# Weight and output slabs interleaved with the attention of the head pairs, in a hybrid encoder step on 8 cores

## The chip, the cores and the metric
The kernel is one program on all 8 cores of one Trainium2 chip, written engine by engine: TensorE (PE in the profile), VectorE (DVE), ScalarE (ACT), GpSimd (POOL) and SyncE (SP, which issues the transfers). Each engine has its own instruction list and works through it strictly in order; semaphores tie the lists together. The metric is the device time of the slowest core in microseconds.

## The reference
One layer of a streaming encoder, for a prompt of 2048 frames and for 8 running streams of 16 new frames each with 1024 cached frames. All inputs are float32.

```python
h = rmsnorm(x, norm_g)
proj = jnp.einsum('btd,de->bte', h, w_in)          # 1024 -> 3592 columns
pu, pg, q, k, v, ag, fl, cb, cc, cx, cgate = jnp.split(proj, ...)
# pool branch: trailing means of pu over 2, 4, 8, 16 frames, minus pu, times pool_w, times silu(pg)
# attention branch, 8 heads of 64, causal, after rmsnorm of q and k per head:
s = einsum(q, K) * scale + Fq - Fk                 # F: cumulative sum of log_sigmoid(fl + b_f)
o = softmax(s) @ V;   b = o * silu(ag)
# conv branch: c = cb * conv3(cc * cx) * silu(cgate)
x_out = x + concat([a, b, c]) @ w_out              # 1024 x 1024
```

The outputs are also the new keys, values, log forget gates and branch states.

## The kernel before
Each core takes 256 of the 2048 prompt rows as queries (32 of every 256, so that causal work is even) and one stream of 16 rows, 272 columns in all; slabs that need a halo have 400. Every core computes keys and values of all 2048 frames in a first stage (until about 233 us). Products of projections are made to full precision from three passes: each operand is split into a high part (rounded by ScalarE) and a low part (the rest, by VectorE), in `three`, lines 1236 to 1238.

The second stage has one written order, `second_stage`, which every engine's `do` follows and of which it takes its own part. It works on *slabs*: 28 blocks of 128 x 1024 values, 20 of them columns of w_in (q, pu, pg, ag, cc, cx, cb, cg) and 8 of the cache (ck keys, cv values), then 8 of w_out. For a slab, SyncE loads it into a ring buffer (`load_slab`, line 520 for the ring's waits), `split` makes the high part on ScalarE (line 748) and the low part on VectorE (line 951), `slab` multiplies it on TensorE into bank 0 or 1 and ScalarE or VectorE evicts it: q is copied, the gates ag, pg and cg go through Silu, cx and cb are taken by VectorE with the short convolution (lines 1022 to 1038). The table `AFTER` says which other steps come behind which slab: norms of q and own keys, the forget sums, the pool branch, the stream's attention over the cache (`sample_q`, `sample_scores`, `sample_turn`, `sample_values`, `sample_out`). The ring has five buffers and a slab is split four ahead of its use.

Then the prompt's attention goes over four pairs of heads. `PAIR_STEPS` is the order of one turn: the steps marked 0 finish pair p, those marked 1 make the scores of pair p+1. A pair has four key blocks. Its scores are eight *fills* (line 1448, with the mask added at 1450), each of two tiles for both heads, evicted into a buffer t of SBUF with scale and forget bias (ScalarE line 878, VectorE line 997). VectorE gathers the block maxima (`block_max`, lines 1007 to 1009) and merges them (`maxima`, line 1185). Then TensorE turns them (`turn`, line 1460), VectorE reduces (1191), TensorE spreads them over the partitions (`spread`, 1283), VectorE subtracts them block by block (`shift`, 1198), ScalarE takes exp (859), TensorE multiplies by the values (`outputs`, 1498), VectorE sums the blocks (`sum`, `sums`, 1207), and the inverse of the sums is spread (`inverse` 1477, `sums_spread` 1485) and multiplied with gate and outputs (`rescale`, `mix`, 1222). In pair 0 the two heads of a fill are evicted by the two engines; in later pairs fills 0 and 1 are shared and ScalarE takes the rest. The scores of pair 0 begin behind slab 25 and mostly follow the last slab. The products of the first five output slabs over the first seven of eight inner blocks are begun within pair 3 (`out_begun`); the last inner block follows when pair 3 is mixed, then the remaining three slabs whole, and each result is added to x and stored (1045).

```python
("turn", 0), ("scores", 1, 0, 0), ("spread", 0), ("out_begun", 0), ("scores", 1, 0, 1), ("shift", 0, 0),
("exp", 0, 0), ("block_max", 1, 0), ("shift", 0, 1), ("exp", 0, 1), ("scores", 1, 1, 0), ("out_begun", 1),
```

Of the kernel before, what the change touches and what calls it, by code (L numbers as in the profile page):

```python
# [62 lines left out]
WEIGHTS = ([("q", p) for p in range(4)] + [(n, j) for j in range(2) for n in ("pu", "pg")]  # L63
           + [("ag", p) for p in range(4)]
           + [(n, j) for j in range(2) for n in ("cc", "cx", "cb", "cg")])
SLABS = WEIGHTS[:12] + [("ck", p) for p in range(4)] + WEIGHTS[12:16] + [("cv", i) for i in range(4)] + WEIGHTS[16:]
CACHED = ("ck", "cv")
RING = 5
# [14 lines left out]
    ("turn", 0), ("scores", 1, 0, 0), ("spread", 0), ("out_begun", 0), ("scores", 1, 0, 1), ("shift", 0, 0),  # L83
    ("exp", 0, 0), ("block_max", 1, 0), ("shift", 0, 1), ("exp", 0, 1), ("scores", 1, 1, 0), ("out_begun", 1),
    ("shift", 0, 2), ("exp", 0, 2), ("sum", 0, 0), ("outputs", 0, 0), ("scores", 1, 1, 1), ("shift", 0, 3),
    ("exp", 0, 3), ("sum", 0, 1), ("block_max", 1, 1), ("out_begun", 2), ("outputs", 0, 1), ("scores", 1, 2, 0),
    ("sum", 0, 2), ("outputs", 0, 2), ("scores", 1, 2, 1), ("sum", 0, 3), ("sums", 0), ("outputs", 0, 3),
    ("block_max", 1, 2), ("out_begun", 3), ("scores", 1, 3, 0), ("inverse", 0), ("sums_spread", 0), ("out_begun", 4),
    ("scores", 1, 3, 1), ("rescale", 0), ("mix", 0), ("block_max", 1, 3), ("maxima", 1), ("mix_split", 0),
]  # L90
FILLS = 8
DVE_FILLS = (0, 1)


OUT_BANKS = 5

TWO_BANKS = 4
# [20 lines left out]
def slab_bank(s):  # L118
    return slab_turn(s) % 2 if s < NS else (0, 1, 2, 3, 5)[(s - NS) % OUT_BANKS]
# [10 lines left out]
def slab_no(kind, j):  # L130
    return SLABS.index((kind, j))
# [21 lines left out]
def encoder_layer(nc, xg0, xg, xe, xr, wk, wv, ws, wo, gain, gq, gk, bf, order, mask, smask, inv_cnt, inv_w,  # L153
                  pool_w, scale_p, conv_w, ck, cv, clf, past_u, past_z,
                  y_out, k_out, v_out, vs_out, lf_out, lfs_out, u_out, us_out, z_out, zs_out):
    with ExitStack() as ctx:
# [87 lines left out]
        H_AT, RING_END = W0 + 76320, 23104  # L244
        S0 = W0
        slab_at = [(S0 + 8192 * b, S0 + 8192 * b + 4096) for b in range(RING - 1)]
        slab_at += [(H_AT + RING_END, H_AT + RING_END + 4096)]

        slab_at += slab_at[0:NOUT // 2]
        slab_at += [(KRAW + 4096 * m, KRAW + 16384 + 4096 * m) for m in range(NOUT // 2)]  # L250
# [3 lines left out]
        MX = S0 + 8192 * (RING - 1)  # L254
# [24 lines left out]
        H0 = FO + 4256
        assert H0 == H_AT and H0 % 32 == 0  # L280
# [27 lines left out]
        T_AT = (H0, ER)  # L308
        t = [at(T_AT[b], f"t{b}", [P, 2, TW]) for b in range(2)]
        H1 = H0 + 20480  # L310
        m_b = at(H1, "m_b", [P, 2, 2, NOWN])
        s_acc = at(H1 + 4096, "s_acc", [P, 2, 2, NOWN])
        scale_o = at(H1 + 8192, "scale_o", [P, NOWN])
        assert H1 + 9216 <= FW
        mask_b = at(FO + 2048, "mask_b", [P, BT, P], BF16)
# [3 lines left out]
        maskt = at(FW + 3328, "maskt", [P, BT, P])  # L319
        x_res = at(H0, "x_res", [P, KT, OS])  # L320
        y_t = [at(H0 + 8704 + 1088 * b, f"y_t{b}", [P, OS]) for b in range(4)]
# [7 lines left out]
        slab_in = [sem(f"slab_loaded{b}") for b in range(RING + NOUT)]  # L329
# [24 lines left out]
        pooled_done, pool_mm, mix_done, mixh_done, mixl_done, conv_done = (sem("pooled_done"), sem("pool_multiplied"), sem("mixed"), sem("mixed_hi"), sem("mixed_lo"), sem("conv_inputs_read"))  # L354
# [12 lines left out]
        MIX_ORDER = (0, 1, 6, 7, 2, 3, 4, 5)  # L367

# [20 lines left out]
        def slab_cols(s):  # L389
# [10 lines left out]
                 7: [("norm", 4), ("norm", 5), ("norm", 6), ("norm", 7), ("windows", 1)],  # L400
                 8: [("sample_q", 0), ("own_keys_out", 0)],
                 9: [("pool", 0)],
                 15: [("sample_scores", 0)],
                 17: [("sample_turn", 0), ("pool", 1)],
                 21: [("heads", 0)],
                 23: [("sample_values", 0), ("conv", 0)],
                 24: [("sample_out", 0)],
                 25: [("scores", (0, 0, 0))],
                 26: [("values_room", 0), ("scores", (0, 0, 1)), ("block_max", (0, 0)), ("scores", (0, 1, 0))],
                 27: [("scores", (0, 1, 1)), ("block_max", (0, 1)), ("conv", 1)]}  # L410
        begun = {step for steps in AFTER.values() for step in steps}
        EARLY = 2

        def second_stage(do):
            do("begin", 0)
            do("split", EARLY)
            for s in range(NS):
                do("slab", s)
                if s == 0:
                    for ahead in range(EARLY + 1, RING - 1):  # L420
                        do("split", ahead)
                if s + RING - 1 < NS:
                    do("split", s + RING - 1)
                for what, n in AFTER.get(s, ()):
                    do(what, n)
            for p in range(-1, PAIRS):
                if p == PAIRS - 2:
                    for m in range(NOUT // 2):
                        do("split", NS + m)
                for what, ahead, *rest in PAIR_STEPS:  # L430
                    if what == "out_begun":
                        if p == PAIRS - 1:
                            do("out_begun", ahead)
                            if ahead < NOUT - NOUT // 2:
                                do("split", NS + NOUT // 2 + ahead)
                    elif 0 <= p + ahead < PAIRS and (what, (p + ahead, *rest)) not in begun:
                        do(what, (p + ahead, *rest))
            for m in range(NOUT):
# [31 lines left out]
        def buf(s):  # L470

            return s % RING if s < NS else RING + s - NS
# [1156 lines left out]
```

## Time and profile before

| what | value |
|---|---|
| median of three runs | 513.84 us (512.04 to 517.04) |
| profiled execution | 511.31 us, its slowest core's span 509.8 us |
| spans of the eight cores | 499.7 to 509.8 us |
| TensorE busy | 432.2 us, 85% of the span |
| VectorE, ScalarE, GpSimd busy | 261.5, 209.8, 71.9 us |
| mean granted TensorE clock | 0.903 of full speed on the slowest core |
| transfers | 37.86 MB, 74 GB/s in the mean |

The profile shows one execution on the slowest core. A busy share says how long an engine had an instruction under way; its idle time counts only where the next engine waits for it. A row of the timeline has the start in us from the span's beginning, the duration in us, the engine, the line, the operation and its output and input tiles; a bracket at the end gives the idle time before it and what ended that. A group's row has the total busy time, the mean duration in ns, and the same for idle time.

### The profile page before, as it was taken

To read this page: it belongs to the slowest core of one execution; us is meant where nothing else is said; L and a number is where in the kernel's file an instruction comes from. 1 tells how busy PE (TensorE), PEld (TensorE's weight loads), DVE (VectorE), ACT (ScalarE), POOL (GpSimd) and SP (SyncE) were. 2 spreads that over 40 slices of the span, in tenths; PEclk is the share of its full clock that TensorE was granted. 3 is DMA by queue.
4 is the path that set the end of the run, shared out by engine and by line. 5 is a ranking of instruction groups with operands and counts; after the bars stand their busy time and mean duration, and the time that the engine had idled before them with its cause. 6 is when DMAs were issued, how large, how long until landed. Compare 5 with 4: busy or idle time off the path is not lost.

```text
span 509.8 us, 9405 instructions; the slowest of 8 cores (499.7 to 509.8 us)
## 1 busy us (share of the span) xinstructions
PE 432.2 (85%) x3424; PEld 399.9 (78%) x3424; DVE 261.5 (51%) x455; ACT 209.8 (41%) x404; POOL 71.9 (14%) x85
## 2 busy tenths in 40 slices
PE   0699899999999999998999899797557584675987
PEld 0699899999999999998989889686436354454977
DVE  1926414171635141404538867454676576685752
ACT  5643351524642425224242534512365285282510
POOL 1000023111022020222338750000000000000000
PEclk9989999999999999999899989978568775685989
DMA  7930202020202020045343744702400200002002
GB/s 200 314 121 1 84 1 84 0 84 2 84 1 84 1 84 1 1 156 145 126 129 95 208 155 132 161 0 80 170 1 0 84 1 1 1 2 87 2 1 87
DMA packets 19804, 37.86 MB, mean 74 GB/s; under 512 B 4488, under 2 KB 13224, under 8 KB 19248
## 3 DMA queue, kind: packets, MB, share of 16 engines
q1 hardware_dynamic: 19760, 37.27, 23.8%
q8 instruction: 28, 0.46, 0.4%
q14 instruction: 16, 0.13, 0.1%
HBM read 34.99 MB, written 2.27 MB: 73 GB/s over the span
## 4 chain that ended last, share of the span: by engine, by line
PE 69%; DVE 14%; ACT 7%; issue 7%; DMA 2%; DVEq 1%; ACTq 0%; SPq 0%
PE banks L1236 19%; PE banks L1238 18%; PE banks L1237 18%; PE banks L1448 4%; PE banks L1291 2%; ACT t L878 2%; DVE t L1198 2%; PE banks L1283 2%; ACT t L859 1%; DVE slab_lo L951 1%; DMA slab_raw<-ws 1%; DVE m_b L1008 1%; PE banks L1498 1%; DVE s_acc L1009 1%; DVE s_acc L1008 1%
## 5 line engine op out<-in xcount | busy, mean ns | idle before, releaser
L1236 PE MATMUL banks<-x_hi,wk_hi 128*128 128x256 f32 (+1 forms) x256 | 75.8, 296 | 16.3 <-DVE wk_lo L936 16.3
L1236 PE MATMUL banks<-wv_hi,x_hi 128*128 128x260 f32 (+1 forms) x272 | 78.2, 287 | 0.0
L1238 PE MATMUL banks<-wv_hi,x_lo 128*128 128x260 f32 (+1 forms) x272 | 77.0, 283 | 0.0
L1237 PE MATMUL banks<-wv_lo,x_hi 128*128 128x260 f32 (+1 forms) x272 | 76.7, 282 | 0.0
L902 DVE TENSOR_REDUCE x_ss<-x_sq 128x256 f32<-128x1024 f32 (+1 forms) x15 | 29.5, 1970 | 86.5 <-ACT x_sq L715 86.5
L1238 PE MATMUL banks<-x_hi,wk_lo 128*128 128x256 f32 (+1 forms) x256 | 73.5, 287 | 0.0
L1237 PE MATMUL banks<-x_lo,wk_hi 128*128 128x256 f32 (+1 forms) x256 | 73.5, 287 | 0.0
L951 DVE TENSOR_TENSOR slab_lo<-slab_raw,slab_hi 128x1024 fp32r<-128x1024 f32 x36 | 44.2, 1244 | 37.5 <-ACT slab_hi L748 37.3
L878 ACT ACTIVATE t<-banks,neg_f,rk 128x192 f32<-128x192 f32 (+3 forms) x100 | 39.7, 478 | 56.5 <-PE banks L1450 56.5
L1236 PEld LDWEIGHTS banks<-x_hi,wk_hi 128*128 128x128 f32 x256 | 49.9, 195 | 16.3 <-issue 16.3
L1236 PE MATMUL banks<-e_hi,slab_hi 128*128 128x272 f32 (+1 forms) x160 | 53.4, 334 | 0.2 <-ACT ag L794 0.2
L1237 PE MATMUL banks<-e_lo,slab_hi 128*128 128x272 f32 (+1 forms) x160 | 51.6, 323 | 0.0
L1238 PE MATMUL banks<-e_hi,slab_lo 128*128 128x272 f32 (+1 forms) x160 | 51.3, 321 | 0.0
L1236 PEld LDWEIGHTS banks<-wv_hi,x_hi 128*128 128x128 f32 (+1 forms) x272 | 49.7, 183 | 0.4
L1237 PEld LDWEIGHTS banks<-wv_lo,x_hi 128*128 128x128 f32 (+1 forms) x272 | 49.7, 183 | 0.4
L1238 PEld LDWEIGHTS banks<-wv_hi,x_lo 128*128 128x128 f32 (+1 forms) x272 | 49.7, 183 | 0.4
L1237 PEld LDWEIGHTS banks<-x_lo,wk_hi 128*128 128x128 f32 x256 | 49.7, 194 | 0.0
L1238 PEld LDWEIGHTS banks<-x_hi,wk_lo 128*128 128x128 f32 x256 | 49.7, 194 | 0.0
L1448 PE MATMUL banks<-q_n,k_raw 64*128 64x256 f32 (+3 forms) x256 | 39.1, 430 | 6.1 <-DVE t L997 3.4
L723 ACT ACTIVATE k_raw<-banks 128x256 f32<-128x256 f32 x32 | 12.2, 383 | 73.7 <-PE banks L1238 73.7
L748 ACT ACTIVATE slab_hi<-slab_raw 128x1024 fp32r<-128x1024 f32 x36 | 37.3, 1055 | 12.6 <-DMA slab_raw<-ws 11.6
L1448 PEld LDWEIGHTS banks<-q_n,k_raw 64*128 64x128 f32 x256 | 25.0, 237 | 16.0 <-issue 14.7
(234 smaller groups left out, 817.4 us busy)
## 6 DMA issues: line engine op xcount, KB each, us to landing
slab_raw<-ws SPq DMA_DIRECT2D x20, 512.0 KB, 4.6
x_raw<-xg SPq DMA_DIRECT2D x7, 1024.0 KB, 5.5
slab_raw<-wo SPq DMA_DIRECT2D x8, 512.0 KB, 4.2
wv_raw<-wv SPq DMA_DIRECT2D x2, 1040.0 KB, 13.7
wk_raw<-wk SPq DMA_DIRECT2D x4, 512.0 KB, 9.7
slab_raw<-ck SPq DMA_DIRECT2D x4, 512.0 KB, 4.0
slab_raw<-cv SPq DMA_DIRECT2D x4, 512.0 KB, 3.5
e_raw<-xe SPq DMA_DIRECT2D x1, 1600.0 KB, 8.8
```

What stands on the lines that cost most here:

```text
L723: act.activation(k_raw[:, p, GROUP * g:GROUP * (g + 1)], bank[:, 0:GROUP], ACT.Copy)
L748: act.activation(slab_hi[buf(s)][:, :], slab_raw[buf(s)][:, :], ACT.Copy).then_inc(slab_h, 1)
L878: done = score_out(p, f, a, lambda out, src, h, j: act.activation(out, src, ACT.Identity, bias=neg_f[:, h // 4, j, h % 4:h % 4 + 1], scale ...
L902: dve.tensor_reduce(x_ss[:, q, 0:W], x_sq_at(g, q).rearrange("p k n -> p n k"), AX_X, ALU.add).then_inc(x_red, 1)
L951: dve.tensor_tensor(slab_lo[b][:, :], slab_raw[b][:, :], slab_hi[b][:, :].bitcast(F32), ALU.subtract).then_inc(slab_l, 1)
L1008: steps.link(dve.tensor_tensor(kept, kept, low, op))
L1198: dve.tensor_tensor(part, part, top.to_broadcast([P, 2, BT, BW[b]]), ALU.subtract).then_inc(shifted, 1)
L1236: pe.matmul(out, hi, rhi, start=first, stop=False)
L1237: pe.matmul(out, hi, rlo, start=False, stop=False)
L1238: return pe.matmul(out, lo, rhi, start=False, stop=last)
L1283: return pe.matmul(banks[:, bank, c0:c0 + rows], by_token, ident[0:rows, 0:rows], start=True, stop=True)
L1448: pe.matmul(out, k_raw[rows, p, P * j:P * j + P], q_n[rows, p, BQ * b:NOWN], start=True, stop=False)
```

## The change
The order of the second stage is rewritten, with the memory and bank layout that it needs. Nineteen of the 28 slabs stay in the slab stage (`IN_WINDOWS`), in a new order: the four q, the pool slabs, ag0, the four cached keys, cc0, cx0 and the four cached values. The eight score fills of pair 0 now come between slabs 8 and 18, through one pair of banks. The nine remaining slabs (cb0, cg0, ag1; cc1, cx1, cb1; cg1, ag2, ag3) come three by three within pairs 0, 1 and 2, at the steps `("weights", 0)`, `("weights", 1)` and `("weights", 3)`. In pair 3 these steps begin output slabs, six in all. The ring has four buffers and a slab is split two ahead; half of the output slabs use the ring too. All score evictions are ScalarE's. The gates ag are written into the mix tile, and the mix tile's splits move from their places behind each mix to the start of pair 3, with the last behind its mix. The two result stores of small states move behind slab 23.

```diff
+SLABS = [("q", 0), ("q", 1), ("q", 2), ("q", 3), ("pu", 0), ("pg", 0), ("pu", 1), ("pg", 1), ("ag", 0),
+         ("ck", 0), ("ck", 1), ("ck", 2), ("ck", 3), ("cc", 0), ("cx", 0), ("cv", 0), ("cv", 1), ("cv", 2), ("cv", 3),
+         ("cb", 0), ("cg", 0), ("ag", 1), ("cc", 1), ("cx", 1), ("cb", 1), ("cg", 1), ("ag", 2), ("ag", 3)]
-RING = 5
+RING = 4
+IN_WINDOWS = 19
 PAIR_STEPS = [
+    ("turn", 0), ("scores", 1, 0, 0), ("spread", 0), ("weights", 0), ("shift", 0, 0), ("exp", 0, 0), ("scores", 1, 0, 1),
+    ("shift", 0, 1), ("exp", 0, 1), ("outputs", 0, 0), ("block_max", 1, 0), ("scores", 1, 1, 0), ("shift", 0, 2),
+    ("exp", 0, 2), ("sum", 0, 0), ("weights", 1), ("outputs", 0, 1), ("scores", 1, 1, 1), ("shift", 0, 3),
+    ("exp", 0, 3), ("sum", 0, 1), ("block_max", 1, 1), ("scores", 1, 2, 0), ("outputs", 0, 2), ("sum", 0, 2),
+    ("weights", 2), ("scores", 1, 2, 1), ("sum", 0, 3), ("sums", 0), ("outputs", 0, 3), ("inverse", 0),
+    ("block_max", 1, 2), ("scores", 1, 3, 0), ("sums_spread", 0), ("rescale", 0), ("mix", 0), ("scores", 1, 3, 1),
+    ("weights", 3), ("block_max", 1, 3), ("maxima", 1),
 ]
+WINDOW_SLABS = ((0, 1, 3), (0, 1, 3), (0, 1, 3))
+OUT_BEGUN = {0: (0,), 1: (1, 2), 2: (3, 4), 3: (5,)}
-DVE_FILLS = (0, 1)
+DVE_FILLS = ()
...
-        EARLY = 2
+        EARLY, AHEAD = 2, 2
         def second_stage(do):
+            def weights(s):
                 do("slab", s)
+                do("split", s + AHEAD)
                 for what, n in AFTER.get(s, ()):
                     do(what, n)
+            do("begin", 0)
+            for s in range(IN_WINDOWS):
+                weights(s)
+            s = IN_WINDOWS
+            for p in range(PAIRS):
+                last = p == PAIRS - 1
+                if last:
+                    for i in range(KT - 1):
+                        do("mix_split", i)
                 for what, ahead, *rest in PAIR_STEPS:
+                    if what == "weights":
+                        if last:
+                            for m in OUT_BEGUN[ahead]:
+                                do("out_begun", m)
+                                if m + AHEAD < NOUT:
+                                    do("split", NS + m + AHEAD)
+                        elif ahead in WINDOW_SLABS[p]:
+                            weights(s)
+                            s += 1
+                    elif 0 <= p + ahead < PAIRS:
                         do(what, (p + ahead, *rest))
...
         def score_bank(p, f, a):
-            return (2, 0)[0 if p == 0 and f < TWO_BANKS else f % 2] + a
+            return (2 if p == 0 or f % 2 == 0 else 5) + a
```

## Rows read from the trace of the kernel before

**Rows 1.** The page's 40 slices: busy tenths of TensorE and its granted clock.
```profile
PE   0699899999999999998999899797557584675987
...
PEclk9989999999999999999899989978568775685989
```

**Rows 2.** Stages: us, busy us (x) of PE, PEld, DVE, ACT, POOL, then clock.
```profile
233.40:288.30 54.90, 53.33 (x434) 50.03 (x433) 32.56 (x79) 20.98 (x42) 28.47 (x39) 0.97 0.49 148
288.30:323.80 35.50, 34.37 (x183) 29.66 (x182) 24.67 (x38) 18.37 (x24) 10.95 (x15) 0.95 0.53 158
323.80:364.90 41.10, 28.28 (x196) 25.50 (x195) 21.80 (x56) 12.57 (x26) 0.00 (x0) 0.79 0.32 89
364.90:398.60 33.70, 21.11 (x188) 15.63 (x189) 21.41 (x29) 17.20 (x34) 0.00 (x0) 0.70 0.10 36
398.60:431.70 33.10, 21.87 (x188) 16.01 (x189) 21.52 (x30) 17.96 (x36) 0.00 (x0) 0.71 0.02 6
431.70:467.20 35.50, 22.58 (x189) 16.58 (x189) 25.89 (x34) 18.62 (x36) 0.00 (x0) 0.69 0.09 33
467.20:509.80 42.60, 36.71 (x284) 34.20 (x284) 21.85 (x30) 8.25 (x8) 0.00 (x0) 0.88 0.08 27
```

**Rows 3.** TensorE in time, pair 1: start us, duration us, line, tile, idle before.
```profile
401.90 1.27 PE L1283 MATMUL banks<-ident,mx 128*128 128x128 f32 x8
...
409.94 3.68 PE L1498 MATMUL banks<-t,v_raw 128*64 128x256 f32 x16 [4.69 <-ACT t L859]
...
427.34 0.67 PE L1448 MATMUL banks<-q_n,k_raw 64*128 64x64 f32 x4
...
431.71 1.09 PE L1460 MATMUL banks<-ident,m_b 128*128 128x128 f32 x4 [3.64 <-DVE m_b L1185]
```

**Rows 4.** VectorE in time, pair 1: same columns.
```profile
405.41 2.28 DVE L1198 TENSOR_TENSOR t<-t,banks 128x2048 f32<-128x2048 f32 x1
...
422.44 0.69 DVE L1207 TENSOR_TENSOR s_acc<-s_acc 128x512 f32<-128x512 f32 x1
```

**Rows 5.** ScalarE in time: table loads and one wide score eviction.
```profile
317.97 1.28 ACT L808 ACT_TABLE_LOAD   x1
...
319.26 0.40 ACT L808 ACTIVATE gate<-banks 128x272 f32<-128x272 f32 x1
...
375.48 1.28 ACT L859 ACT_TABLE_LOAD   x1 [2.26 <-DVE t L1198]
...
411.97 1.70 ACT L878 ACTIVATE t<-banks,neg_f,rk 128x192 f32<-128x192 f32 x4
```

**Rows 6.** The page's groups of a slab's split, of the score products, and the slab transfers.
```profile
L951 DVE TENSOR_TENSOR slab_lo<-slab_raw,slab_hi 128x1024 fp32r<-128x1024 f32 x36 | 44.2, 1244 | 37.5 <-ACT slab_hi L748 37.3
...
L748 ACT ACTIVATE slab_hi<-slab_raw 128x1024 fp32r<-128x1024 f32 x36 | 37.3, 1055 | 12.6 <-DMA slab_raw<-ws 11.6
...
L1448 PE MATMUL banks<-q_n,k_raw 64*128 64x256 f32 (+3 forms) x256 | 39.1, 430 | 6.1 <-DVE t L997 3.4
...
slab_raw<-ws SPq DMA_DIRECT2D x20, 512.0 KB, 4.6
```

**Rows 7.** TensorE in time: one slab at each level of the clock.
```profile
313.88 0.29 PE L1236 MATMUL banks<-e_hi,slab_hi 128*128 128x272 f32 x1
...
316.90 0.40 PE L1236 MATMUL banks<-slab_hi,pt_hi 128*128 128x512 f32 x1
...
471.10 0.57 PE L1236 MATMUL banks<-mix_hi,slab_hi 128*128 128x272 f32 x1
...
475.43 0.28 PE L1236 MATMUL banks<-mix_hi,slab_hi 128*128 128x272 f32 x1
```

**Rows 8.** VectorE in time: the new queries' split and the short convolution.
```profile
283.02 3.72 DVE L1121 TENSOR_TENSOR qs_lo<-q_n,qs_hi 64x16 fp32r<-64x16 f32 x8
...
309.76 0.42 DVE L1022 TENSOR_TENSOR z<-banks,c_in 128x256 f32<-128x256 f32 x1 [0.56 <-PE banks L1238]
...
313.46 0.16 DVE L1036 COPY zs_tail<-z_s 128x2 f32<-128x2 f32 x1
```

More of the change, by code:

```diff
@@ L82 @@
 PAIR_STEPS = [
[L83 to L89, printed above, removed]
-]
+    ("turn", 0), ("scores", 1, 0, 0), ("spread", 0), ("weights", 0), ("shift", 0, 0), ("exp", 0, 0), ("scores", 1, 0, 1),
[5 more added lines that the diff above has]
+    ("weights", 3), ("block_max", 1, 3), ("maxima", 1),
+]
+WINDOW_SLABS = ((0, 1, 3), (0, 1, 3), (0, 1, 3))
+OUT_BEGUN = {0: (0,), 1: (1, 2), 2: (3, 4), 3: (5,)}
 FILLS = 8
-DVE_FILLS = (0, 1)
-OUT_BANKS = 5
-TWO_BANKS = 4
+DVE_FILLS = ()
+OUT_PSUM = (0, 1, 2, 3, 5, 6)
+OUT_BANKS = len(OUT_PSUM)
 ARENA = 212320
@@ L405, in encoder_layer @@
[L405 to L410, printed above, removed]
+                 10: [("scores", (0, 0, 1))],
+                 11: [("block_max", (0, 0))],
+                 12: [("sample_scores", 0), ("scores", (0, 1, 0))],
@@ new lines, in encoder_layer @@
+                 13: [("scores", (0, 1, 1)), ("sample_turn", 0), ("pool", 1)],
+                 14: [("block_max", (0, 1)), ("scores", (0, 2, 0))],
+                 15: [("scores", (0, 2, 1))],
+                 16: [("block_max", (0, 2)), ("scores", (0, 3, 0))],
+                 17: [("scores", (0, 3, 1))],
+                 18: [("sample_values", 0), ("block_max", (0, 3)), ("maxima", (0,)), ("sample_out", 0)],
+                 20: [("conv", 0)],
+                 23: [("results_out", 0)],
@@ L411, in encoder_layer @@
+                 25: [("conv", 1)]}
         begun = {step for steps in AFTER.values() for step in steps}
[L412 removed]
+        EARLY, AHEAD = 2, 2
         def second_stage(do):
[L415 to L417 removed]
+            def weights(s):
                 do("slab", s)
[L419 to L423, printed above, removed]
+                do("split", s + AHEAD)
@@ L424, in second_stage @@
                 for what, n in AFTER.get(s, ()):
                     do(what, n)
[L426 to L429, printed above, removed]
-                for what, ahead, *rest in PAIR_STEPS:
[L431 to L436, printed above, removed]
+            do("begin", 0)
@@ L437, in second_stage @@
                         do(what, (p + ahead, *rest))
+            do("mix_split", KT - 1)
+            for m in range(OUT_BANKS, NOUT):
+                if m + AHEAD < NOUT:
+                    do("split", NS + m + AHEAD)
             for m in range(NOUT):
@@ L793, in do @@
                     elif kind == "ag":
-                        done = act.activation(ag[:, j, :], bank[:, 0:OS], ACT.Silu)
+                        done = act.activation(mix_raw[:, 2 + j, :], bank[:, 0:OS], ACT.Silu)
                     elif kind == "pu":
@@ L1424, in do @@
                     pe.wait_ge(order_in, 16 * 7)
+                    pe.wait_ge(f_done, 2)
                     if n:
-                        pe.wait_ge(mix_done, n)
-                    pe.matmul(banks[:, 3, 0:OS], pw[:, n, :], pooled[:, :], start=True, stop=True).then_inc(pool_mm, 1)
+                        pe.wait_ge(mix_p, n)
+                    pe.matmul(banks[:, 4, 0:OS], pw[:, n, :], pooled[:, :], start=True, stop=True).then_inc(pool_mm, 1)
                 elif what == "scores":
```

233 lines of the change are left out of this document (103 added, 130 removed).

## The prediction

> **What bounds the kernel now.** I read the page's slices first: TensorE is nearly full for two thirds of the span and then falls to 4 to 8 tenths, and its granted clock falls with it [rows 1]. The stages say the same in numbers [rows 2]. The first two, 90.4 us, are weight and cache slabs at 94 to 97% TensorE. The third, 41.1 us, holds the last four weight slabs and the scores of pair 0, and TensorE works 28.3 us of it. Pairs 0, 1 and 2 take 33.7, 33.1 and 35.5 us with TensorE busy 21 to 23 us of each, at a mean clock of 0.70, a mix of 2.4 and 1.2 GHz. No other engine is full there either: VectorE works 21.5 us of pair 1, ScalarE 18. So a pair is bound by a chain that goes round the engines. In pair 1 it runs: maxima turned and spread, spread done at 403.17, the shift of block 0 on VectorE at 405.41, exp on ScalarE, outputs of block 0 on TensorE at 409.94 after 4.69 us idle, then the later blocks and the block sums until 423.13, the inverse and the last score fills until 428.01, their eviction, block maximum and merge until the next turn at 431.71 [rows 3, 4].
>
> **What is removed.** The slab stage loses nine weight slabs (cb0, cg0, ag1 to ag3 and cc1, cx1, cb1, cg1), and the scores of pair 0 go between the cached slabs. A 272-column slab takes TensorE 3.02 us at the upper clock (313.88 to 316.90) and 4.33 us when it begins at the lower one (471.10 to 475.43) [rows 7]. Where does pair 0 now start its turn? Up to slab ag0 nothing changes. Then ag1, ag2, ag3 no longer cover the preparation of the new queries, whose VectorE half ends at 286.74 [rows 8] and which the first cached slab waits for: that slab starts at about 287.0 where it started at 288.3, so only 1.3 of those three slabs' 9 us come back. From 288.3 to 323.8 went 35.5 us [rows 2], with cb0 and cg0 in it: 35.5 - 6.3 = 29.2. The eight score fills are at most 39.1/4 = 9.8 us per pair from mixed clocks [rows 6]; I take 7, nearest the full clock. With one buffer of two banks each fill waits for the eviction of the one before, 4 x 0.43 = 1.70 us or more now that ScalarE does both heads [rows 5]; with the convolution's 3.9 us ahead of a split on VectorE [rows 8] and the last maxima, I put 7 us of holes, between 3 and 12. Turn of pair 0: 287 + 29.2 + 7 + 7 = 330, where it was 365. Saved: 35 us (30 to 39).
>
> **What is added, per pair.** Three slabs per pair enter at fixed places of every engine's order. ScalarE's part of such a window is: wait for the slab's products, evict it (0.40 us), round the high half of the slab two further on (1.06 us). VectorE's is: wait for that, subtract the low half (1.24 us) [rows 5, 6]. Everything behind in those two orders waits, and that is the point of the working, for it is the chain's own work that stands there.
> *Window 0* stands ahead of the shift. Spread to shift was 2.24 us [rows 3, 4]. Now: slab 3.02, eviction 0.40, high 1.06, low 1.24, four handovers of 0.1 = 6.1, or +3.9. In pair 0 the slab is cb0, evicted by VectorE in 0.43, so ScalarE rounds early: 3.02 + 0.43 + 1.24, +2.7, and +1.4 as the clock is low there = +4.1. In pair 1 it is cc1, 400 columns, 4.45 us (3.02 x 400/272, an estimate): +5.3.
> *Window 1* stands between the exp of block 2 and the shift of block 3. From the start of outputs 0 to the sums' end went 13.2 us [rows 3, 4]. Now: outputs 3.68, a fill 0.9, slab 3.02, a table load 1.28 [rows 5], eviction 0.40, high 1.06, low 1.24, then shift 3, two block sums, a block maximum, two sums and the merge on VectorE, 7.4 us (0.69 + 1.9 + 1.9 + 1.4 + 0.85 + 0.69, by size from the shift and the merge), handovers 0.5: 19.5, or +6.3. In pair 1 cx1 makes it 3.68 + 0.9 + 4.45 + 3.9 (convolution chain) + 1.24 + 7.4 + 0.4 = 22, +8.8.
> *Window 3* stands ahead of the last block maximum. Fill 7 to turn was 3.70 us. Now the slab at the lower clock 4.33, table 1.28, eviction 0.40, high 1.06, low 1.24, block maximum 0.85, merge 0.69, handovers: 9.8, or +6.1. In pair 1 (cb1, no ScalarE eviction) 8.0, +4.3. This slab does cover the eviction of fill 7, which is in the figure.
> *Tables.* The gates (Silu) cg0, ag1, cg1, ag2, ag3 now fall between exps, and each return to Exp costs another 1.28 us. Pair 0 had one such load and needs none at its first exp (-1.3); pairs 1 and 2 gain one each (+1.3).
> *Score evictions by ScalarE alone*: VectorE loses 2 us of work per pair, ScalarE gains it. In the chain they stand where the slab's products run, so I count nothing; if those are shorter than I think, up to 2 us a pair show.
>
> Pair 0: 4.1 + 6.3 + 6.1 - 1.3 = +15.2. Pair 1: 5.3 + 8.8 + 4.3 + 1.3 = +19.7. Pair 2: 3.9 + 0.4 (a convolution product) + 6.3 + 6.1 + 1.3 = +18.0 to a pair of 33.1, but its four output splits (2.4 us of pair 2's excess) go elsewhere: +15.6 to the 35.5 it took. Added: 50.5 us. Pair 3 swaps what comes last: seven mix splits now stand ahead of its turn (2.6 us of VectorE), six output slabs instead of five are begun, one fewer whole slab (3.0) is left: +2, of 42.6 [rows 2].
>
> **The rest.** The ring of four loads slab n+4 when n is done; a transfer lands in 4.6 us [rows 6], the two halves take 2.3, and three slabs are 9 us: hidden by weight slabs, not by the short cached ones, which is in the 7 us of holes. SyncE's result stores wait for the second convolution in pair 1, ahead of one slab load that is needed two windows later: nothing.
>
> Sum: -35 + 50.5 + 2 = +17.5 us. The profiled execution took 511.31 us (span 509.8); the median of the runs shown is 513.84, 2.5 higher. 513.8 + 17.5 = 531.
>
> **Rivals.** *TensorE's holes take the slabs (16%).* Pair 1 leaves TensorE 11.2 us free [rows 2], and three slabs are 9 to 10.5 us; at the upper clock a pair needs about 21.9 x 0.71 = 15.5 us and the slabs of TensorE. If the waits overlap work that was idle anyway, a pair grows by 4, not 17: -35 + 12 + 2 gives 493, and half-way 505. It decides from 11 us per pair down (33/3). For it: the idle shares. Against: each engine's order is fixed, and ScalarE and VectorE stand at the slab while the shift and the maximum wait.
> *The clock stays up (12%).* After 3.64 and 4.69 us of idling the turn, the first fills and outputs 0 run at the lower level: outputs 0 take 3.68 us [rows 3], up to half of it by the level. If the slabs keep 2.4 GHz, each pair saves about 5 us: 531 - 15 = 516. Against: the new holes ahead of outputs 0 and of the turn are 5 us and more. The Trainium skill, TensorE: Matmul & The Clock Gate, section "What's actually happening", has it that the lower level is the default and activity releases it; by that rule the slabs would help where they stand and not in these holes.
> *A full stop before each table load (6%).* The load at 317.97 starts with no idle time before it [rows 5]; the forecast counts 1.28. If ScalarE had first to run empty for as long again, nine loads on the path would add 11 us: 542. The Trainium skill, ScalarE: Activation LUTs, section "What ACT_TABLE_LOAD costs", gives about 1.38 us of drain with each switch; by it the sum would be some 12 us higher. The trace does not bear it out.
> *The ring starves (5%).* If a transfer took twice its 4.6 us, a round of the ring would need 9.2 + 2.3 = 11.5 us against the 9 of three slabs, 2.5 short; with four of the seven rounds short, 10 us: 541.
>
> **Chances.** Forecast 61%, itself 522 to 540. A measurement tells 1%, about 5 us, from no change. Faster: 16%, the holes. Within 1% (509 to 519): 13%. Slower: 71%. Range 507 to 543: below it lies the better half of the first rival, above it little.
>
> **What would show it.** Pair 0's turn at 325 to 335 us. Between turns 46 to 54 us. In window 0 the shift waiting on the low half of a slab, not on the spread. ACT_TABLE_LOAD thirteen times instead of five. The clock in the pairs at 0.75 or less. I would be wrong if turns lie under 44 us apart, or if the shift starts within 3 us of the spread.

## The result and the profile after

The changed kernel takes 541.2 us (median; 540.08 to 542.46), beside 513.8 us of the kernel before in the same session: ratio 1.052, 95% interval 1.043 to 1.061. It is slower by 5%. A fourth execution of the kernel before, of 536.1 us, fell into a slower state of the chip and is left out of this. The forecast was +17.5 us (+3.4%) on 513.8; measured are +27. The profiled execution took 540.08 us, its slowest core's span is 538.5.

The page's slices and the windows cut at the turns of the pairs, kernel after, in the columns of [rows 1, 2]:

```profile
PE   0699899999999999999969997658748673774897
...
PEclk9989999999999999999988887795778575755878
```

```profile
276.30:328.20 51.90, 41.65 (x235) 32.03 (x235) 34.48 (x69) 30.50 (x61) 14.45 (x26) 0.86 0.41 125
328.20:381.00 52.80, 34.61 (x261) 28.62 (x262) 24.09 (x35) 24.81 (x44) 0.00 (x0) 0.73 0.20 68
381.00:435.00 54.00, 35.97 (x261) 29.75 (x262) 26.09 (x41) 22.06 (x41) 0.00 (x0) 0.74 0.20 31
435.00:490.70 55.70, 35.05 (x260) 29.00 (x261) 23.54 (x30) 31.06 (x55) 0.00 (x0) 0.64 0.15 49
490.70:538.50 47.80, 40.34 (x284) 37.41 (x284) 26.29 (x39) 11.33 (x11) 0.00 (x0) 0.75 0.07 24
```

Pair 0 turns at 328.16 where it turned at 364.95: 36.8 us saved. The pairs then take 52.8, 54.0 and 55.7 us instead of 33.7, 33.1 and 35.5 [rows 2]: 60.3 us lost. TensorE is busy 35 us in each, 13 more than before, so of some 20 us that a pair grew, 7 are new idle time. Pair 3 takes 47.8 instead of 42.6. The balance on the spans is -36.8 + 60.3 + 5.2 = +28.7, which is 538.5 less 509.8.

The page's row of the low half's split, and what the engines waited for in pairs 0 to 2 (us in total, times, longest), kernel after:

```profile
L943 DVE TENSOR_TENSOR slab_lo<-slab_raw,slab_hi 128x1024 fp32r<-128x1024 f32 x36 | 44.3, 1239 | 82.1 <-ACT slab_hi L747 81.9
```

```profile
DVE slab_lo L943 <- ACT slab_hi L747: 46.8, 6, 9.4
...
PE banks L1488 <- ACT t L852: 24.6, 6, 8.7
...
PE banks L1464 <- DVE s_acc L1190: 16.4, 3, 6.3
PE banks L1450 <- DVE m_b L1167: 11.5, 3, 6.0
```

VectorE idled 37.5 us ahead of all 36 low halves before [rows 6], now 82.1, and 46.8 of that in six places of the pairs. How that comes about is read in window 0 of pair 1, where one has to lay three engines side by side. TensorE, ScalarE, VectorE in time, kernel after (start, duration, engine, line, tile, idle before and its releaser):

```profile
384.24 1.47 PE L1268 MATMUL banks<-ident,mx 128*128 128x128 f32 x8
385.46 0.43 PE L1221 MATMUL banks<-e_hi,slab_hi 128*128 128x400 f32 x1
...
389.74 0.34 PE L1223 MATMUL banks<-e_hi,slab_lo 128*128 128x400 f32 x1
...
398.80 3.50 PE L1488 MATMUL banks<-t,v_raw 128*64 128x256 f32 x16 [7.51 <-ACT t L852]
```

```profile
390.29 0.50 ACT L802 ACTIVATE c_in<-banks 128x400 f32<-128x400 f32 x1 [3.72 <-PE banks L1223]
390.69 1.05 ACT L747 ACTIVATE slab_hi<-slab_raw 128x1024 fp32r<-128x1024 f32 x1
```

```profile
391.84 1.23 DVE L943 TENSOR_TENSOR slab_lo<-slab_raw,slab_hi 128x1024 fp32r<-128x1024 f32 x1 [9.01 <-ACT slab_hi L747]
392.98 2.28 DVE L1178 TENSOR_TENSOR t<-t,banks 128x2048 f32<-128x2048 f32 x1
```

The maxima are spread by 385.7, and that is all the shift at 392.98 needs. But ScalarE's next instruction in its order is the eviction of the slab (390.29), whose products end at 390.3; behind it stands the high half (390.69), behind that VectorE's low half (391.84), and behind that the shift. VectorE stands still for 9.01 us ahead of that low half, and TensorE for 7.51 us ahead of the outputs of block 0. Neither half has any use for the slab just multiplied: they prepare the one two places further on (its raw data is there in time: experiment 1 rounds it before the slab's products end). ACT_TABLE_LOAD stands 13 times in the trace instead of 5.

The profiled core 7 had a mean granted clock of 0.871, core 0 one of 0.907. On core 0 the pairs take 51.0, 53.4, 55.3 and 44.9 us. So about 3 of pair 3's 47.8 us and 2 of pair 0's 52.8 go with the lower clock of core 7; pairs 1 and 2 hardly differ.

### The profile page after: what moved, and what is told of

It is laid out like the page before. It is cut to its first block, busy times and chain, and to the rows that moved or that the text cites. A ratio compares the mean times of both kernels' runs of the same rounds, so it can differ in the third digit from the quotient of the medians.

```text
span 538.5 us, 9345 instructions; the slowest of 8 cores (529.6 to 538.5 us)
## 1 busy us (share of the span) xinstructions
PE 443.9 (82%) x3424; PEld 408.2 (76%) x3424; DVE 247.3 (46%) x427; ACT 230.2 (43%) x440; POOL 67.3 (12%) x85
## 4 chain that ended last, share of the span: by engine, by line
PE 72%; DVE 12%; issue 8%; ACT 7%; DMA 1%; DVEq 0%; SPq 0%; ACTq 0%
PE banks L1221 19%; PE banks L1223 18%; PE banks L1222 18%; PE banks L1436 4%; PE banks L1488 4%; PE banks L1276 2%; DVE t L1178 2%; ACT slab_hi L747 2%; PE banks L1268 2%; ACT t L852 1%; ACT t L870 1%; PE banks L1464 1%; DMA x_raw<-xg 1%; DVE s_acc L999 1%; DVE s_acc L998 1%
## 5 line engine op out<-in xcount | busy, mean ns | idle before, releaser
L1221 PE MATMUL banks<-x_hi,wk_hi 128*128 128x256 f32 (+1 forms) x256 | 75.8, 296 | 15.9 <-DVE wk_lo L928 15.9
L943 DVE TENSOR_TENSOR slab_lo<-slab_raw,slab_hi 128x1024 fp32r<-128x1024 f32 x36 | 44.3, 1239 | 82.1 <-ACT slab_hi L747 81.9
L870 ACT ACTIVATE t<-banks,neg_f,rk 128x256 f32<-128x256 f32 (+3 forms) x128 | 51.1, 484 | 64.3 <-PE banks L1438 64.2
L1221 PEld LDWEIGHTS banks<-x_hi,wk_hi 128*128 128x128 f32 x256 | 49.9, 195 | 15.9 <-issue 15.9
L1221 PE MATMUL banks<-e_hi,slab_hi 128*128 128x272 f32 (+1 forms) x160 | 54.9, 343 | 0.0
L1488 PE MATMUL banks<-t,v_raw 128*64 128x256 f32 (+3 forms) x256 | 27.8, 373 | 26.8 <-ACT t L852 26.8
L1488 PEld LDWEIGHTS banks<-t,v_raw 128*64 128x64 f32 x256 | 18.4, 164 | 33.8 <-issue 32.5
## 6 DMA issues: line engine op xcount, KB each, us to landing
wk_raw<-wk SPq DMA_DIRECT2D x4, 512.0 KB, 10.6
```

Of the source, the lines that this page charges most:

```text
L870: done = score_out(p, f, a, lambda out, src, h, j: act.activation(out, src, ACT.Identity, bias=neg_f[:, h // 4, j, h % 4:h % 4 + 1], scale ...
L943: dve.tensor_tensor(slab_lo[b][:, :], slab_raw[b][:, :], slab_hi[b][:, :].bitcast(F32), ALU.subtract).then_inc(slab_l, 1)
L1221: pe.matmul(out, hi, rhi, start=first, stop=False)
L1488: mm = pe.matmul(banks[HD * a:HD * a + HD, 4, BQ * b:NOWN], v_raw[:, h // 4, j, vcols], cut(t[p % 2], a, b)[:, tau, :], start=(j == 0), st ...
```

## Experiments

The theory: what costs is the in-order wait of ScalarE and VectorE at each slab (the *queue*). The rivals: the table loads; the low clock in the holes; the extra TensorE work itself; a fault in the rest of the change (ring, banks, evictions on ScalarE).

**1. Same slabs in the same places, but the halves of slab n+2 ahead of the eviction of slab n (in the pairs only).**

```diff
+                if s >= IN_WINDOWS:
+                    do("split", s + AHEAD)
                 do("slab", s)
...
-                do("split", s + AHEAD)
+                if s < IN_WINDOWS:
+                    do("split", s + AHEAD)
```

> Only the order of two steps changes, for the nine slabs within the pairs: the split of the slab two further on stands ahead of the eviction of this one, not behind it. Theory of the queues (the cost of a window is what waits behind the eviction in the order of ScalarE and VectorE): VectorE's low half no longer waits for TensorE's slab. In window 0 the shift starts 3.5 to 4.5 us behind the spread instead of 7.3; in window 3 the last block maximum waits for fill 7 alone and turn follows fill 7 by 5 to 6 us instead of 8 to 11.5. Pairs 0 to 2 fall from 53 to 56 us to 40 to 46, the whole by 25 to 40 us, to about 508. Rival, the clock: TensorE's order is unchanged and the holes stay, so the time falls by 5 us at most, 536. Rival, the added TensorE work itself: no change.

Measured: 513.62 us, ratio 0.999 (0.997 to 1.001). Pairs 44.0, 46.4, 45.9, 45.0. VectorE in time, window 0 of pair 1 (its turn at 374.43, spread done at 377.35):

```profile
379.56 1.23 DVE L946 TENSOR_TENSOR slab_lo<-slab_raw,slab_hi 128x1024 fp32r<-128x1024 f32 x1 [3.71 <-ACT slab_hi L750]
380.71 3.95 DVE L1181 TENSOR_TENSOR t<-t,banks 128x2048 f32<-128x2048 f32 x2
```

Spread to shift is 3.4 us instead of 7.3. One exchange of two steps, with all the slabs, loads of tables and products left as they are, takes back 27.6 us: the whole loss against the kernel before. That is the queue, shown. Of the 60.3 us by which pairs 0 to 2 had grown it takes back 26.2; the rest of their growth is still there, and is made up for by the earlier first turn. Part of the gain comes by way of the clock, which is 0.75, 0.81 and 0.74 in these pairs instead of 0.73, 0.74 and 0.64, with less idle time to fall in. What is left between halves and shift is the high half and the low half themselves.

**2. All nine slabs ahead of the pairs again, the rest of the change kept.**

```diff
-IN_WINDOWS = 19
+IN_WINDOWS = 28
...
-WINDOW_SLABS = ((0, 1, 3), (0, 1, 3), (0, 1, 3))
+WINDOW_SLABS = ((), (), ())
```

> All 28 slabs go ahead of the pairs, none into a pair; everything else of the change stays (pair 0's scores among the slabs, ring of four, split two ahead, ScalarE alone evicting scores, six output slabs begun). Theory of the queues: the nine slabs cost 27 to 32 us where they now stand, turn 0 comes at 355 to 360 us; pairs 0 to 2 take 33 to 37 us each as before the change; 505 to 518 us in all, 511 the likeliest, so the interleaving of the slabs alone costs 25 to 35 us of the change's 27. Rival, that the ring of four, the single buffer or ScalarE's evictions cost: 525 and more, with pairs of 40 us.

Measured: 510.84 us, 0.992 (0.990 to 0.994). Its stages: nine slabs, then pairs 0 to 3:

```profile
328.20:363.70 35.50, 30.61 (x207) 30.03 (x206) 13.86 (x32) 10.88 (x14) 0.00 (x0) 0.95 0.67 137
363.70:399.80 36.10, 20.85 (x189) 15.42 (x187) 21.88 (x27) 19.91 (x40) 0.00 (x0) 0.72 0.15 53
399.80:432.50 32.70, 21.08 (x188) 15.90 (x189) 19.53 (x25) 17.32 (x36) 0.00 (x0) 0.76 0.02 6
432.50:467.20 34.70, 23.02 (x188) 17.04 (x188) 19.75 (x26) 19.36 (x44) 0.00 (x0) 0.70 0.11 34
467.20:509.20 42.00, 36.08 (x284) 33.57 (x284) 26.10 (x39) 11.07 (x12) 0.00 (x0) 0.90 0.08 27
```

The interleaving alone costs 541.2 - 510.8 = 30 us; all the rest of the change (order, ring, banks, evictions) gains 0.8%. The expectation put the turn of pair 0 at 355 to 360; it came at 363.65, because the nine slabs cost 3.9 us each at the front, DMA share 0.67, not 3.0. Interleaving therefore has 35.5 us to give, if its slabs can be had for less than 3.9 us each.

**3. The gates in the windows without Silu** (they are copied; that part of the computation is left out), so that ten of the thirteen table loads go (the expectation counted eight).

```diff
-    done = act.activation(mix_raw[:, 2 + j, :], bank[:, 0:OS], ACT.Silu)
+    done = act.activation(mix_raw[:, 2 + j, :], bank[:, 0:OS], ACT.Silu if n < IN_WINDOWS else ACT.Copy)
...
-    done = act.activation(gate[j][:, :], bank[:, 0:OS], ACT.Silu)
+    done = act.activation(gate[j][:, :], bank[:, 0:OS], ACT.Silu if n < IN_WINDOWS else ACT.Copy)
```

> The five gates that are evicted within the pairs (cg0, ag1, cg1, ag2, ag3) are copied without Silu, so that this part of the computation is left out and no table is changed within the pairs. Forecast: eight of thirteen table loads go, 1.28 us each, seven or eight of them on the chain: 8 to 10 us less, 532. Rival, a full stop ahead of each load: about 2.7 us each, 18 to 20 us less, 522. Rival, loads hidden in waits: under 3 us.

Measured: 525.78 us, 1.021 (1.017 to 1.024): 15.4 us less than the change. Pairs 49.4, 53.3, 49.3, 41.9. Nine of the loads stood in pairs 0 to 2, three, one and five of them; these pairs are 3.4, 0.7 and 6.4 us shorter, 10.6 in all or 1.2 for each load, which is what a load that costs its own 1.28 us gives. 5.9 more lie in pair 3, which held one load and ran at 0.91 here and at 0.75 there; the first turn is 1.3 later. A full stop before each load would have given about twice the 1.2, and the trace has no stop either. ScalarE in time, kernel after:

```profile
375.07 1.28 ACT L793 ACT_TABLE_LOAD   x1 [4.28 <-PE banks L1223]
376.36 0.40 ACT L793 ACTIVATE mix_raw<-banks 128x272 f32<-128x272 f32 x1
```

The 4.28 us ahead of this load are the wait for the slab; load and activation follow each other without a gap. The loads at 466.32 in this kernel and at 317.97 in the kernel before [rows 5] come behind a busy ScalarE and have no idle time before them. The Trainium skill, ScalarE: Activation LUTs, section "What ACT_TABLE_LOAD costs", gives 1283 ns for the load, which the rows confirm, and some 1.38 us of drain beside it, which no load in these rows shows.

**4. TensorE kept busy in its three holes of a pair**: 14 products of constants ahead of outputs 0, 14 ahead of the inverse, 12 ahead of the turn, into columns that nobody reads.

```diff
+            def busy(bank, c0, times):
+                for _ in range(times):
+                    pe.matmul(banks[:, bank, c0:c0 + P], ident[:, :], ident[:, :], start=True, stop=True)
...
+                    pe.wait_ge(shifted, NBLK * (n + 1))
+                    busy(7, 0, 14)
                     pe.wait_ge(sums_done, n + 1)
```

> TensorE multiplies a constant by itself into unused bank columns where it has to wait: 14 products of 128 columns ahead of the outputs of block 0, 14 ahead of the inverse, 12 ahead of the turn (4 to 8 us each time). Nothing else changes. Theory of the clock: the granted clock of the pairs rises from 0.64 to 0.74 to above 0.9, turn, first fills, spread, outputs 0, inverse and the slab in window 3 run at the upper level, and each pair gets 4 to 7 us shorter: 541 falls to 520 to 529. Theory of the queues alone: the waits lie on the other engines, the gain is under 5 us; where the fillers outlast a hole, up to 5 us are lost.

Measured: 529.09 us, 1.028 (1.026 to 1.030). Pairs 0 to 3:

```profile
329.40:374.30 44.90, 37.59 (x341) 32.79 (x341) 24.06 (x35) 24.77 (x44) 0.00 (x0) 0.92 0.20 70
374.30:428.70 54.40, 44.75 (x340) 38.87 (x341) 26.00 (x41) 22.05 (x41) 0.00 (x0) 0.85 0.13 31
428.70:480.60 51.90, 39.38 (x340) 33.91 (x340) 23.51 (x30) 30.94 (x55) 0.00 (x0) 0.86 0.16 53
480.60:527.10 46.50, 41.19 (x340) 38.58 (x340) 26.19 (x39) 11.33 (x11) 0.00 (x0) 0.94 0.07 25
```

TensorE in time, same kernel: the inverse of pairs 0, 1 and 2, with what the fillers ahead of it left idle.

```profile
362.16 1.02 PE L1473 MATMUL banks<-ones,s_acc 128*128 128x1 f32 x8 [0.19 <-DVE s_acc L1190]
...
415.92 1.02 PE L1473 MATMUL banks<-ones,s_acc 128*128 128x1 f32 x8 [3.05 <-DVE s_acc L1190]
...
465.46 1.43 PE L1473 MATMUL banks<-ones,s_acc 128*128 128x1 f32 x8 [1.77 <-DVE s_acc L1190]
```

The fillers gave back 12 us, unevenly: pair 0 fell by 7.9 us, pair 2 by 3.8, pair 1 not at all. They did not fill every hole; ahead of the outputs of block 0 they left 4.20 us idle in pair 1 and 5.66 in pair 2. So the 12 us are what these fillers gave, and what an upper level throughout would give is not shown. The queue's wait stays when the clock rises: in pair 1 the shift still starts 7.8 us behind the spread, and at 0.85 the pair still takes 54.4 us.

**5 to 7. One slab per pair, in window 0, 1 or 3 alone.** The other six go ahead of the pairs; the three that remain (cg1, ag2, ag3) are all gates, so that most of these pairs hold loads of a table (to Silu and back to Exp) that experiment 2 has not.

```diff
-IN_WINDOWS = 19
+IN_WINDOWS = 25
...
-WINDOW_SLABS = ((0, 1, 3), (0, 1, 3), (0, 1, 3))
+WINDOW_SLABS = ((0,), (0,), (0,))
```

> The change with 25 slabs ahead of the pairs and one slab in each of pairs 0, 1, 2 (cg1, ag2, ag3, all Silu), at window 0, behind the spread. Against the run with all slabs ahead (510.8): each pair grows by the wait of the shift (3.9, up to 5.3 us) and a table load (1.28), and a slab of 3.2 us leaves the front. Shift 7 us behind the spread. 518 to 524, 520. If windows hide their slab: 501.

> As before, with the one slab at window 1, between the exp of block 2 and the shift of block 3. Forecast: each pair grows by 6.3 us (slab, table, eviction, both halves, and the second table load), the front loses 3.2: outputs 0 to the sums' end 19 to 20 us instead of 14 to 15.5. 518 to 524, 521. If hidden: 501.

> As before, with the one slab at window 3, ahead of the last block maximum. Forecast 6.1 us per pair plus the load of the next exp, 1.28, less 3.2; the slab runs wholly at the lower clock (5.4 to 5.7 us in the changed kernel) which adds 1.3: turn 9.5 to 11.5 us behind fill 7. 522 to 530, 526. If hidden: 501.

| slab in window | us, ratio (interval) | pairs 0, 1, 2 | over experiment 2 |
|---|---|---|---|
| 0 | 517.83, 1.008 (1.004 to 1.012) | 44.2, 41.3, 41.0 | +8.0, +8.6, +6.3 |
| 1 | 515.25, 1.004 (1.000 to 1.008) | 41.6, 40.2, 40.5 | +5.4, +7.5, +5.8 |
| 3 | 523.61, 1.018 (1.009 to 1.028) | 43.6, 43.7, 41.6 | +7.4, +11.0, +6.9 |

A slab whose products take 3.0 us at the upper clock costs a pair 7.6, 6.2 and 8.4 us in the mean. All exceed the 3.9 us that it costs ahead of the pairs, so none of these windows pays for a gate. The margin is smaller than it looks on two counts. Taking these three slabs out of the front brought the first turn forward by 15.9, 13.8 and 13.5 us, which is 5.3, 4.6 and 4.5 each. And against experiment 2 the pairs hold four, six and five table loads more. Without them, by an estimate from 1.28 us a load, a slab would cost 5.9, 3.7 and 6.3 us, so that for a slab that is no gate window 1 would come out about even; no run has such a slab alone. The three add to 22.3 us per pair, and all three together took 19.6 (with other slabs among them): they hardly cover one another. In each kernel VectorE's wait for the high half is in the slab's window alone (25.8, 19.0 and 23.8 us for three). Window 1 is the cheapest, and still no hole that a slab fills for nothing.

**8, 9. A version of the same idea without the queue.** The halves of slab n+2 go where ScalarE and VectorE have room; the slab's eviction leaves its place behind the products and goes behind the chain's next work. In the second of the two VectorE also has its share of the score evictions back.

```diff
+    ("ahead", 0), ("turn", 0), ("scores", 1, 0, 0), ("spread", 0), ("weights", 0), ("shift", 0, 0), ("exp", 0, 0),
...
+    ("block_max", 1, 2), ("emptied", 0), ("emptied", 1), ("scores", 1, 3, 0), ("sums_spread", 0), ("rescale", 0),
+    ("mix", 0), ("ahead", 3), ("scores", 1, 3, 1), ("weights", 3), ("block_max", 1, 3), ("maxima", 1), ("emptied", 3),
...
-DVE_FILLS = ()
+DVE_FILLS = (0, 1)
```

> Within the pairs TensorE's order stays as changed; the splits and evictions of the nine slabs move in the orders of ScalarE and VectorE to where these wait anyway: the three splits to the pair's start, behind the second block sum, and ahead of the last fill; the evictions of windows 0 and 1 behind the third block maximum, that of window 3 behind the merge. The gates thus stand together, with one change of tables there and back in pairs 0 and 2: 7 loads in all instead of 13. Theory of the queues: a window then costs only TensorE's own time where it is not a hole: pairs of 35 to 39 us, turn 0 at 330, pair 3 at 42 to 45; 482 to 500 in all, 491 the likeliest. Rival, that TensorE's slabs lengthen the pair by their own length wherever they stand: 9 to 12 us per pair over x2's, 515 and more. Rival, the clock: as the halves-first run, 514.

> As the run with late evictions, and VectorE again evicts one head of fills 0 and 1, in pair 0 too. If ScalarE's evictions of fill 0 and 1 stand on the chain, each pair falls by 1 to 2 us: 3 to 6 us less than the run with late evictions. If they are hidden, or VectorE's order is the tighter one, no change or 1 to 3 us more.

Measured: 493.72 us, 0.955 (0.950 to 0.960), and 491.77 us, 0.952 (0.948 to 0.956). The second is 4.8% less than the kernel before and 9% less than the change. Not all of this is the queue: as the gates are now evicted together, seven table loads are left of thirteen, and at the 1.2 us of experiment 3 the six that went are worth about 7 us, an estimate. Pair 0 turns at 326.0, and spread to shift is 0.11 us in all pairs. Sharing the evictions gave 2 us where 3 to 6 were expected, which the intervals don't tell from nothing. Pairs 0 to 3 of the second, and its largest waits in pairs 0 to 2:

```profile
326.00:365.00 39.00, 31.07 (x261) 26.81 (x262) 26.22 (x39) 19.25 (x37) 0.00 (x0) 0.78 0.21 75
365.00:407.40 42.40, 32.21 (x262) 27.82 (x261) 27.76 (x46) 21.45 (x39) 0.00 (x0) 0.84 0.17 39
407.40:444.20 36.80, 29.11 (x261) 25.13 (x262) 25.23 (x34) 19.36 (x37) 0.00 (x0) 0.81 0.23 74
444.20:490.40 46.20, 37.09 (x285) 34.01 (x283) 26.52 (x39) 14.90 (x20) 0.00 (x0) 0.89 0.11 36
```

```profile
PE banks L1473 <- DVE s_acc L1199: 20.2, 3, 6.7
DVE slab_lo L952 <- ACT slab_hi L756: 15.5, 5, 4.7
```

A pair with three slabs takes 37 to 42 us, 2 to 10 us more than one without (experiment 2). This is what the first rival of the prediction had in mind: the holes of TensorE do take the slabs, once nobody else waits at them. The nine come at (38.96 + 42.39 + 36.80 - 103.58)/9 = 1.6 us each, 103.58 being the same three pairs of experiment 2, and 4.3 us more are lost in pair 3. Balance of the spans against experiment 2: the first turn 37.7 earlier, +14.6, +4.3, which is -18.8, and the medians differ by 19.1.

**10. The sharing of fills in the kernel of experiment 2.**

```diff
-DVE_FILLS = ()
+DVE_FILLS = (0, 1)
```

> As the run with all slabs ahead of the pairs, and VectorE again evicts one head of fills 0 and 1. Pairs 0 and 2 took 36.2 and 34.7 us there against 33.7 and 33.1 to 35.5 before the change. If ScalarE's evictions cost on the chain, 2 to 5 us less than 510.8; if not, the same within 1 us.

Measured: 512.11 us, 0.988 (0.982 to 0.994), beside 0.992 of experiment 2: no difference. Who evicts the scores is worth nothing that these runs can tell.

**11. The third slab in the hole ahead of the inverse** (built on 9), the largest wait that is left.

```diff
-    ("weights", 2), ("scores", 1, 2, 1), ("sum", 0, 3), ("sums", 0), ("outputs", 0, 3), ("inverse", 0),
+    ("weights", 2), ("scores", 1, 2, 1), ("sum", 0, 3), ("sums", 0), ("outputs", 0, 3), ("weights", 4), ("inverse", 0),
```

> As the run with late evictions and shared fills (491.8), and the third slab of each pair goes ahead of the inverse, where TensorE waited 6.7 us for the block sums; the first slab's eviction moves behind the last exp. Theory of the queues: the slab (3.0 to 4.5 us) fits into the hole, and fill 7 to turn falls from 5 to 6 us to 3.7. The clock stays up through inverse, fills 6 and 7 and the turn, 1 to 2 us more. Pairs of 34 to 37 us, 480 to 487 in all. Rival, the sums' chain is longer than it looks or the slab's banks wait: no change.

Measured: 493.53 us, 0.960 (0.953 to 0.967), no gain. The time from the last score fill to the next turn did fall in pairs 0 and 2, from 5.5, 6.1 and 4.9 us to 3.6, 6.1 and 3.6, but the sums ended later: 29.3, 31.1 and 32.1 us after the turn where it had been 28.1, 30.8 and 26.5. Pair 2 took 41.2 us for 36.8, pair 3 43.4 for 46.2. The expectation missed that the slab at its old place already covered the eviction of the last fill, and that the first slab's eviction had to be moved ahead of the block sums to free its bank. What of the two cost pair 2 its 4.4 us was not taken apart.

**12. Sixteen products of constants ahead of the inverse** (built on 9).

```diff
+                    pe.wait_ge(shifted, NBLK * (n + 1))
+                    busy(7, 0, 16)
                     pe.wait_ge(sums_done, n + 1)
```

> As the run with late evictions and shared fills (491.8), with 16 filler products of 128 columns ahead of the inverse alone, where TensorE waits 6.7 us for the block sums and then takes 5.1 to 5.7 us for the third slab at the lower clock. Theory of the clock: inverse, fill 6, sums_spread, fill 7 and that slab run at the upper level, the slab in 3.0 to 3.3 us; fill 7 to turn falls from 5 to 6 us to 3.7, the stretch from the sums' end to fill 7 from 5.5 to 4 to 4.5; 2.5 to 3.5 us per pair, 8 to 11 in all: 481 to 485. Rival, the chain runs over VectorE there and the slab is covered: under 3 us. Where the fillers outlast the hole: slower.

Measured: 497.54 us, 0.969 (0.966 to 0.971), slower than without them. TensorE in time, pair 1, kernel with the fillers: fillers, inverse, first products of the third slab.

```profile
395.07 3.84 PE L1307 MATMUL banks<-ident 128*128 128x128 f32 x32
...
401.87 1.83 PE L1479 MATMUL banks<-ones,s_acc 128*128 128x1 f32 x8 [2.96 <-DVE s_acc L1199]
...
407.10 0.59 PE L1230 MATMUL banks<-e_hi,slab_hi 128*128 128x272 f32 x1
407.49 0.43 PE L1231 MATMUL banks<-e_lo,slab_hi 128*128 128x272 f32 x1
```

They fill 3.84 us of a hole of 6.73 and leave 2.96 idle, and the slab behind begins in the same steps of 0.43 us as without them; from it to the turn go 5.5, 6.1 and 4.9 us in both kernels. Pairs 0 to 2 are unchanged (38.8, 42.4, 36.8); pair 3 is 3.5 us longer, where the fillers stand in the way of the end. The rest of the 5.8 us is not explained: the profiled core came to its first turn at 332.1 and core 1 at 328.9, but the other six at 323.5 to 325.8, where the cores of kernel 9 come at 323.6 to 326.4. What the lower clock costs kernel 9 stays open.

## Why the prediction was right or wrong

Direction, cause and order of size were right: 541.2 lies in the range of 507 to 543, near its upper end, and just above the 522 to 540 of the forecast itself. The number alone would not have told it from the two rivals at 541 and 542; the traces and experiment 3 do. Of the signs named, all came but one: the turns are 52.8, 54.0 and 55.7 us apart, the last outside the 46 to 54. The steps, with the profiled span (forecast 527.3 on the span, measured 538.5, +11):

- **Turn of pair 0** at 330: measured 328.2, by two misses that partly cancel. The first cached slab was put at 287.0 and started at 283.4, as VectorE's half of the new queries ended at 282.95 and not at 286.74 [rows 8]. From there to the turn the sum had 43.2 us, and it took 44.8; the 7 us of holes and the 7 us of fills in it were not taken apart. That its slabs were worth 35.5 us ahead of the pairs is confirmed by experiment 2.
- **Window 0**: in pair 0 the sum had 2.24 + 4.1 = 6.3; measured 4.8, as the slab took 3.5 us where 3.02 and 1.4 for the low clock were put. In pair 1 the sum had 2.24 + 5.3 = 7.5 from spread to shift; measured 7.3, in the order in which it was worked out. In pair 2 it had 6.5 with no table load; measured 7.7. **The step failed there by an omission**: cg1 is a gate, its load of 1.28 us stands in this window too (ScalarE, 443.16), and the sum counted such a load in windows 1 and 3 only.
- **Window 1**: in pair 1 22 us from outputs 0 to the sums' end; measured 22.6. In pairs 0 and 2 19.5; measured 21.1 and 20.8. **The mis-sized term is VectorE's chain**: "7.4 us" took, from the shift of block 3 (355.50) to the end of the sums (363.95), 8.45, and a product of the convolution branch of 0.4 (355.14) stands ahead of it; the fill took 1.5 us where 0.9 was put, in part at the lower level of the clock. The rise was also smaller on paper, as it was counted from pair 1's 13.2 us; pairs 0 and 2 had taken 12.0 and 12.1.
- **Window 3**: pair 1 8.0, measured 8.1. In pairs 0 and 2 9.8; measured 11.6 and 11.3. **The mis-sized term is the slab's 4.33 us**: it took 5.66 and 5.37. The row it came from [rows 7] was of a slab that began at the lower level and ended at the upper; behind the hole ahead of the inverse (up to 6.3 us, the waits above) the slab of pair 0 (369.33 to 374.99) ran at the lower level up to its last products, and this is the window of TensorE just ahead of it, busy from end to end and at 0.50, the 1.2 GHz level:

```profile
366.00:369.40 3.40, 3.40 (x33) 2.78 (x33) 2.47 (x6) 1.29 (x4) 0.00 (x0) 0.50 0.00 0
```
- **From the sums' end to the last fill** the sum had no term. It took 5.45 us in each of the three pairs, where it had been 4.1, 4.9 and 4.3: **3 us put at nothing**. Experiment 2, with no slab in the pairs, has 5.5, 5.2 and 5.5 as well, so the rest of the change brings this and not the slabs.
- **Table loads**: thirteen, as forecast. Their price in the pairs was right at 1.28 us each; the term for window 0 is missing, above.
- **Score evictions by ScalarE, "count nothing"**: right in the sum, and for another reason than given. Experiment 2 has the shift of pair 1 0.11 us behind the spread where it was 2.24 [rows 3, 4]; outputs 0 come 2 us earlier, and by the sums' end 1.4 of the 2 are given back. This is not because ScalarE evicts: in experiment 10 VectorE evicts its heads again and the shift stands as close. It is the new order, in which the second fill (`("scores", 1, 0, 1)`) comes behind the first shift. VectorE in time, pair 1, first the kernel before, then experiment 10:

```profile
404.49 1.00 DVE L997 TENSOR_SCALAR t<-banks,rk,neg_f 128x256 f32<-128x256 f32 x2 [1.21 <-PE banks L1450]
```

```profile
407.39 2.29 DVE L1178 TENSOR_TENSOR t<-t,banks 128x2048 f32<-128x2048 f32 x1 [0.71 <-PE banks L1268]
...
409.60 0.99 DVE L987 TENSOR_SCALAR t<-banks,rk,neg_f 128x256 f32<-128x256 f32 x2
```

- **Pair 3**, +2: measured +5.2, of which 2.9 go with the lower clock of that core; on core 0 the pair took 44.9, which is +2.3.
- By pair: forecast 48.9, 52.8, 51.1, 44.6; measured 52.8, 54.0, 55.7, 47.8. The misses add to +13, the turn gives 2 back.

**The rivals.** *TensorE's holes take the slabs*: false of this kernel, as the order is fixed, and it is what experiments 8 and 9 made true; 491.8 is near the 493 worked out for that case. *The clock stays up*: it fell to 0.64 to 0.75 instead; kept up in part by fillers it gave 12 us, where 15 were put. *Full stop before a table load* and *the ring starves*: neither is seen; a transfer takes 4.7 us where it took 4.6, a load costs 1.2 us (experiment 3), and one exchange of two steps takes back the loss.

## What to carry to other kernels

When work is put into the holes of one engine, list what the *other* engines have to do for it at that place, and who stands behind that in their orders: here a product of 3.0 us cost 6.2 to 8.4, table loads among it. Start the preparation of a later tile ahead of any wait on the present one, and evict a result only where the chain has gone past or the bank is needed; the same slabs in the same windows then went from +5% to -5%, with six table loads fewer on the way. A hole is worth filling by its cost per item there against its cost in the full stage (1.6 against 3.9 us here, or 2.1 with what pair 3 lost), not by the idle share.

## What the runs showed of the hardware

- The granted clock went with the idling that was left, not with the products that were added. In experiment 12 the fillers ran at the upper level (1.00 from 395.07 to 398.9); TensorE then idled 2.96 us, and the stretch behind (401.87 to 407.1) ran at 0.50, as it did without fillers. In experiment 4 the hole ahead of the inverse kept 0.19, 3.05 and 1.77 us of idling in pairs 0, 1 and 2, and the third slab behind it took 3.27, 5.77 and 4.39 us. The Trainium skill, TensorE: Matmul & The Clock Gate, section "What's actually happening", says that the lower level is the default and that activity releases the upper one. The clocks of 0.92, 0.85 and 0.86 in these pairs, where they had been 0.73, 0.74 and 0.64 without fillers, agree with it; what experiment 12 adds is that its fillers did not keep the level through the idling behind them.
- Slabs in the full stage were not bound by TensorE alone: in experiment 2 nine took 3.9 us each with TensorE busy 30.6 of the 35.5 us, at a DMA share of 0.67 and a clock of 0.95. Its three waits there, 4.9 us in all, were for the low half of a slab.
